# Order of the projection jobs at the block boundaries of a differential attention stage

**Profiler page.** The page is one execution under the profiler, slowest core; times in us unless marked ns, Lnnn a source line. Parts: engine busy times, 40 slices in busy tenths (PEclk is TensorE's granted clock), DMA queues, the critical chain, the costliest instruction groups (busy, mean ns, idle before and its releaser), DMA issues.

```text
span 1880.2 us, 28861 instructions; the slowest of 8 cores (1875.3 to 1880.2 us)
## 1 busy us (share of the span) xinstructions
PE 1787.5 (95%) x11712; PEld 920.5 (49%) x11712; DVE 789.4 (42%) x1314; ACT 722.1 (38%) x996; POOL 137.0 (7%) x165
## 2 busy tenths in 40 slices
PE   4999999999999999978999999989999999999997
PEld 2444444444554455533566666664454444344443
DVE  1334342422743256643544544445562242424228
ACT  5430111021842356631377777772362101010115
POOL 1010000000011100051000000002100100000000
PEclk9999999999999999998999999999999999999999
DMA  9351324413052434074010201006802522334004
GB/s 207 101 70 21 40 40 45 56 23 35 12 52 26 47 33 50 2 63 40 4 16 5 18 2 18 2 1 70 94 2 44 63 27 32 47 46 56 1 1 179
DMA packets 128479, 79.48 MB, mean 42 GB/s; under 512 B 68768, under 2 KB 116160, under 8 KB 128352
## 3 DMA queue, kind: packets, MB, share of 16 engines
q0 software_dynamic: 123328, 59.06, 28.5%
q1 hardware_dynamic: 5024, 18.58, 2.9%
HBM read 128.28 MB, written 8.39 MB: 73 GB/s over the span
## 4 chain that ended last, share of the span: by engine, by line
PE 88%; DVE 3%; ACT 3%; DMA 3%; POOL 1%; issue 1%; DVEq 0%; ACTq 0%; POOLq 0%
PE P L432 16%; PE B L404 15%; PE P L700 8%; PE P L413 8%; PE B L413 8%; PE B L1108 6%; PE B L711 4%; PE P L1092 4%; PE B L849 3%; DMA R<-ffn_w_up 2%; PE P L1306 2%; PE B L845 2%; PE B L585 1%; PE B L1043 1%; PE B L1052 1%; PE B L882 1%
## 5 line engine op out<-in xcount | busy, mean ns | idle before, releaser
L445 ACT ACTIVATE R<-B 128x512 f32<-128x512 f32 x176 | 105.1, 597 | 698.1 <-PE B L404 698.0
L404 PE MATMUL B<-hT,R 128*128 128x512 bf16 x1408 | 337.6, 383 | 11.1 <-DMA R<-ffn_w_up 9.0
L432 PE MATMUL P<-R 128*128 128x512 bf16 x1408 | 313.0, 379 | 1.0 <-DVE xs L478 0.3
L1183 ACT ACTIVATE R<-P 128x1024 bf16<-128x1024 f32 x256 | 255.1, 1024 | 88.4 <-PE P L1092 45.6
L404 PEld LDWEIGHTS B<-hT,R 128*128 128x128 bf16 x1408 | 137.9, 99 | 179.2 <-issue 18.6
L478 DVE SCALAR_TENSOR_TENSOR xs<-P,xs 128x512 f32<-128x512 f32 x256 | 177.0, 692 | 112.7 <-PE P L432 112.1
L432 PEld LDWEIGHTS P<-R 128*128 128x128 bf16 x1408 | 132.1, 97 | 175.5 <-issue 28.9
L700 PE MATMUL P<-hT,R 128*128 128x512 bf16 x768 | 183.2, 383 | 15.8 <-DMA R<-w_gate 15.8
L1108 PE MATMUL B<-R 128*128 128x129 bf16 x2048 | 162.9, 220 | 10.4 <-DVE R L1218 8.2
L413 PE MATMUL B<-hT,R 128*128 128x512 bf16 x704 | 168.6, 383 | 0.0
L464 DVE TENSOR_TENSOR R<-B,R 128x512 bf16<-128x512 f32 x88 | 60.9, 692 | 255.4 <-PE B L413 248.1
(11 more groups left out here) (157 smaller groups left out, 1677.3 us busy)
## 6 DMA issues: line engine op xcount, KB each, us to landing
R<-ffn_w_gate POOLq DMA_DIRECT2D x22, 512.0 KB, 9.4
R<-ffn_w_up POOLq DMA_DIRECT2D x22, 512.0 KB, 12.4
R<-ffn_w_down POOLq DMA_DIRECT2D x6, 1536.0 KB, 20.2
y<-R SPq DMA_DIRECT2D x16, 512.0 KB, 2.7
R<-w_in POOLq DMA_DIRECT2D x28, 256.0 KB, 8.9
xs<-x SPq DMA_DIRECT2D x3, 2048.0 KB, 15.9
R<-w_gate POOLq DMA_DIRECT2D x24, 256.0 KB, 5.8
R<-nab POOLq DMA_DIRECT2D x4, 768.0 KB, 8.9
```

What stands on the lines that cost most here:

```text
L404: ins = e.matmul(pg, lhsT=wgs[s][sl][:, k, cc * 128:(cc + 1) * 128], rhs=hT[:, k, n * 512:(n + 1) * 512], start=(k == 0), stop=(k == KD - 1))
L432: ins = e.matmul(bk(4 + d % 2), lhsT=actT[:, c, t * 128:(t + 1) * 128], rhs=wds[gi % 2][:, c, j * 512:(j + 1) * 512], start=(c == 0), stop ...
L445: e.activation(out=sgs[u % 2], in_=bk(u % 2), func=AF.Silu)._wait_ge(sm[f"f{s}_gate"], u + 1).then_inc(sm[f"f{s}_silu"], 1)
L1183: e.activation(out=dE[U % 3], in_=pairs[U % 2][:, :], func=AF.Exp, bias=-SLOPES[blk // 4] * 512.0 * abs(kt // 4 - blk % 4))._wait_ge(sm["d ...
```

**Old kernel.**

| what | value |
|---|---|
| median of 3 runs | 1883.55 us (1883.38 to 2066.9) |
| profiled execution, its own time | 1881.83 us |
| its span, core 0 | 1880.2 us (cores 1875.3 to 1880.2) |
| mean granted TensorE clock, core 0 | 0.990 (0.989 to 0.993 on the others) |
| TensorE matmul busy | 1787.5 us, 95% |
| DVE busy | 789.4 us, 42% |
| ScalarE busy | 722.1 us, 38% |
| GpSimd busy | 137.0 us, 7% |

**Task.**

```python
DIFF_HEADS, DIFF_QK_DIM, DIFF_V_DIM, Q_BLOCK = 4, 64, 128, 128
dq, dk, dv = parts of h @ w_in            # h = RMSNorm(x), 1024 channels
# for each head, with its two maps 1 and 2:
alibi = -slope * abs(qpos[:, None] - kpos[None, :])
p1 = softmax(q1 @ k1.T * 64 ** -0.5 + alibi)
p2 = softmax(q2 @ k2.T * 64 ** -0.5 + alibi)
out = (p1 - lam * p2) @ v                 # 2048 x 128
o_diff = rmsnorm(out, diff_subln) * (1.0 - 0.2)
y_diff = o_diff.reshape(2048, 512) @ w_br_diff
```

**Modification.** Three things are moved; no instruction of TensorE, ScalarE or DVE is added or removed. The q job leaves `jobs` and runs whole, eight matmuls in a row, in the unit with kt 0, between `scores(U + 2)` and `values(U)`. The k job runs at kt 4 to 7, and the v job behind it, at kt 9 to 12 (before: v at 5 to 8, k at 10 to 13). DVE's order within a block becomes: the three accumulator copies (now a function `raw`), `free_q`, the rest of `block_end`, `free_k`, `normed`, `free_v`, `free_t` (before: copies and rest of `block_end`, `free_q`, `free_v`, `normed`, `free_k`, `free_t`).

```diff
-            for kind in ("q", "v", "k", "T"):
+            for kind in ("q", "k", "v", "T"):
...
             def jobs(U):
                 blk, kt = U // 16, U % 16
-                if kt < 4 and blk < 15:
-                    job_q(blk, [2 * kt, 2 * kt + 1])
-                if blk < 12 and 5 <= kt <= 8:
-                    if kt == 5 and blk % 4 == 0:
+                if blk < 12 and 4 <= kt <= 7:
+                    if kt == 4 and blk % 4 == 0:
                         e.wait_ge(sm[f"wsl{(blk // 4 + 1) % 2}"], wsl_due[9 + blk // 4])
-                    job_v(blk, [2 * (kt - 5), 2 * (kt - 5) + 1])
-                if blk < 12 and 10 <= kt <= 13:
-                    job_k(blk, [2 * (kt - 10), 2 * (kt - 10) + 1])
+                    job_k(blk, [2 * (kt - 4), 2 * (kt - 4) + 1])
+                if blk < 12 and 9 <= kt <= 12:
+                    job_v(blk, [2 * (kt - 9), 2 * (kt - 9) + 1])
                 if blk and kt == 15:
                     job_t(blk)
...
                 if U + 2 < 256:
                     scores(U + 2)
+                if U % 16 == 0 and U < 240:
+                    job_q(U // 16, range(KD))
                 values(U)
                 jobs(U)
...
-            def block_end(blk):
-
+            def raw(blk):
                 for b in range(3):
...
+            def block_end(blk):
                 e.reciprocal(out=drc, in_=dA[:, :, :, 128])._wait_ge(sm["d_raw"], 3 * blk).then_inc(sm["d_rc"], 1)
...
             for blk in range(16):
                 if blk:
-                    block_end(blk)
+                    raw(blk)
                 if blk < 15:
                     free_q(bk(7), blk + 1, JOB["q", blk])
+                if blk:
+                    block_end(blk)
+                if blk < 12:
+                    free_k(bk(7), blk // 4 + 1, blk % 4, JOB["k", blk])
+                if blk:
+                    normed(blk)
                 if blk < 12:
                     free_v(bk(7), blk // 4 + 1, blk % 4, JOB["v", blk])
                 if blk:
-                    normed(blk)
-                if blk < 12:
-                    free_k(bk(7), blk // 4 + 1, blk % 4, JOB["k", blk])
-                if blk:
                     free_t(blk)
+            raw(16)
             block_end(16)
```

**After the run.** About level: a run takes 0.25% less time than it did.

The changed kernel takes 1879.01 us (median of 13 runs), the kernel before 1884.54 in the same comparison. The ratio is 0.9975 (95% interval 0.9966 to 0.9984): 4.7 us faster, clear of noise but far inside 2%. The forecast was 1879.2 us, 4.3 us less than before.

What follows compares the result with a forecast made beforehand. TensorE, with 88% of the chain, was taken as the bound, so only its idle time or added work counts. Terms -9.9 - 4.7 + 0.6 + 6.8 + 1.7 + 1.2 = -4.3 us give 1879.2 us; range 1875 to 1884.

Steps and rivals of the forecast that it cites:

- queries ahead, with kt 13 to 15: Eleven blocks: queries before values save 9.9 us; three units without a job at kt 13 to 15 cost 0.6 us.
- keys ahead: Change of head: keys evicted long before kt 14, so the three waits for them (L1194) go; -4.7 us.
- late summary, blocks 1-11: DVE's summary comes after ScalarE wants it at kt 6; TensorE then idles before the scores of kt 9; +6.8 us.
- slow copies: Blocks 2, 6, 10: L1210's copies beside GpSimd's load issue, now ahead of the summary, take 1.04 not 0.59; +1.2 us.
- blocks 12-14: ScalarE sets the pace from exponential 7, which moves to T0+8.60; +1.7 us, and the boundary gain there is gone.
- The boundary: Start of a block: queries run while values wait for the accumulator copies; 0.90 us gained at each of eleven blocks.
- the bound of 0.9: L1224 beside GpSimd's issue loses nothing by the rule; else up to 0.3 us in each of three blocks, 0.9 in all.
- No overlap from L1210 to L1221: DVE, query eviction to summary: nothing overlaps by the quadrant rule; otherwise the sum would be better by 1.3 us.
- (a): Rival: no stall, as the summary ends before ScalarE wants it; -16.7 us, 1866.9 us; chance 0.08.
- (b): Rival: half of ScalarE's stall for the summary is hidden; -10 us, 1873.5 us; chance 0.12.
- (c): Rival: summary later still in DVE's queue; each 0.1 us costs 1.4 us, at 0.6 us 1887.7 us; chance 0.16.
- (d): Rival: boundary does not close, values find another wait or queries start late; -1.2 us, 1882.4 us; chance 0.06.

Runs made afterwards that it cites:

- e2: The changed kernel with ScalarE's two small instructions (L1176, L1178) at kt 8 instead of kt 6; ratio 0.991 to the kernel before, stage 301.8 us.
- e3: The kernel before with only keys moved to kt 5 to 8, values to 10 to 13, and DVE's evictions to match; ratio 0.9974, stage 313.5 us.
- e6: The changed kernel with GpSimd's loads of blocks 2, 6 and 10 released one job later; stage 312.2 us.
- e1: The changed kernel with DVE making the block's summary ahead of the query eviction; ratio 0.995 to the kernel before, stage 309.0 us.
- e5: The changed kernel with one more DVE product ahead of L1221 in each block, delaying the summary; ratio 1.005 to the kernel before, stage 324.4 us.

**Why the prediction held, point by point.**

**Sum.** -4.3 forecast, -4.7 measured, with every part a sum of blocks. The parts' errors come to 2.1 us if each is counted as a size and to 0.4 in the sum: that it came so near is in part luck. So is the median, 1879.01 against 1879.2, as that of the kernel before stood 1 us higher in this comparison than the one that I started from.

| term | forecast | measured | from |
|---|---|---|---|
| queries ahead, with kt 13 to 15 | -9.9 + 0.6 | -9.1 | e2 - e3, blocks 1-11 |
| keys ahead | -4.7 | -5.2 | e3 - before |
| late summary, blocks 1-11 | +6.8 | +6.2 | changed - e2, less the next |
| slow copies | +1.2 | +1.9 | changed - e6 |
| blocks 12-14 | +1.7 | +1.6 | changed - before |

**The boundary** was right in size but not everywhere: block 1 has no transposition ahead of it, so its T0 lies earlier against TensorE (the queries start at T0+0.55 there and not T0+0.14), and it gained 0.52 and not 0.90; I forecast "near 20.8" and it took 21.15. The others gave 0.84 to 0.90.

**The keys** were undersized by 0.5. The wait of 1.57 counts from the modelled end of the last matmul, 0.16 after the moment at which the next could have been issued. A gap on TensorE's row is short by that much, I take it; no run isolates it, but e3 gave 1.74 per change of head.

**The late summary** was right in mechanism, time and place, up to 0.04 us in block 14. ScalarE waited 1.1 to 1.4 us in eleven of the blocks 1 to 14, where I had 1.3 to 1.5, and 2.0 to 2.1 in blocks 2, 6 and 10, behind the slow copies. TensorE's new idle was put 0.6 too high over blocks 1 to 11.

**The slow copies** were undersized, 1.9 for 1.2, within the bound of 0.9 that I had kept. But the reason was not L1224 of before (now L1225): it was the small L1222, a `tensor_scalar` from SBUF to SBUF, 0.48 instead of 0.23. The rule that I cited (the Trainium skill, SBUF — State Buffer, Who interferes with whom) names `tensor_scalar` beside copies among the instructions that can take the shared port pair; I had read it for the copies alone. The trace agrees with it: L1222 took 0.48 beside the issue in blocks 2, 6 and 10 and 0.23 in every other. That two-input products lose nothing against DMA issue is borne out: in e1's block 2, L1225 and L1228 ran beside GpSimd at their usual 1.29 and 0.69:

```profile
972.32 1.29 DVE L1225 TENSOR_TENSOR R<-R,stat 128x512 f32<-128x512 f32 x2
973.02 2.63 POOL L1010 DMA_DIRECT2D R<-w_in  x3 [80.58 <-PE B L1043]
...
973.65 0.69 DVE L1228 TENSOR_TENSOR R<-R 128x512 f32<-128x512 f32 x1
```

**No overlap from L1210 to L1221** (the Trainium skill, VectorE: DVE Perf Modes, Two Vector instructions with no wait between them): the trace agrees, 1223.27+0.59 = 1223.86 and the reciprocal at 1223.89. e5 shows the other side of it: two instructions on the same partitions overlapped by 0.08.

**The rivals.** (a), no stall, is what e2 brings about: -16.9, against my -16.7. (b), half the stall hidden, did not come: the waits stand above. (c), the slower one, is e5: 0.61 us later at the summary's end costs 0.6 in most blocks and puts the stage 5.6 us above that of the kernel before, 1.7 of it by the clock (last section). So by the stage the sign of this change did hang on a third of a microsecond in DVE's queue; the interval of e5's ratio holds 1. (d) fell: the values wait at block 15 alone.

**What to carry to other kernels.**

When an engine is given a new order, list what each of the other engines takes from it and when, not only what the change is for: here the query evictions, moved up to free a bank, pushed a small result past the point where ScalarE wanted it, and its in-order queue passed the delay on to TensorE. Before a wait is paid for, ask whether the consumer can come later: on top of this change, moving two small instructions from kt 6 to kt 8 was worth more than twice the change. And test each part of a combined change alone: one of these two parts was a loss that the other one hid.

**What the runs showed of the hardware.**

A stall can cost more than its length. In e5 TensorE waited 2.29 us for an exponential in block 14, and soon after its matmuls ran at the lower of its two clock levels, 1.2 GHz instead of 2.4: eight 129-column matmuls took 1.07 us and not 0.62, until about 1240.7, when they were back.

```profile
1236.96 0.22 PE L1096 MATMUL P<-R 128*128 128x128 bf16 x1 [2.29 <-ACT R L1183]
...
1237.62 1.07 PE L1108 MATMUL B<-R 128*128 128x129 bf16 x8
...
1239.56 1.07 PE L1108 MATMUL B<-R 128*128 128x129 bf16 x8
...
1241.15 0.62 PE L1108 MATMUL B<-R 128*128 128x129 bf16 x8
```

Block 14 grew by 2.25 us and its neighbours by 0.60, so the clock cost 1.7 us once, and six of the other seven cores show the same. In blocks 12 and 13 on these cores, with stalls of 2.29 and 2.06 us, the clock stayed at 1.00, and in the changed kernel it did so with TensorE's waits of up to 1.7 us. It is not block 14 as such: on core 4 of the same execution the clock fell in blocks 12 and 13 and stayed up in block 14. These are its windows of blocks 12 and 14:

```profile
1185.49:1206.46 20.97, 18.29 (x175) 12.66 (x176) 8.79 (x19) 15.72 (x18) 0.00 (x0) 0.92 0.01 2
...
1227.46:1247.15 19.69, 17.07 (x183) 12.28 (x186) 8.79 (x19) 15.70 (x18) 0.00 (x0) 1.00 0.01 2
```

The wait was the same in block 14 of core 4 as in that of the others, 2.29 us. So a stall of this length is followed by the lower clock in one place and not in another, and what decides it stays open. I had not expected either that a `tensor_scalar` of only four elements a partition is held up by GpSimd's DMA issue, by 0.25 us, more than its own run.
